# Expert weights of a one-core MoE layer: six transfers of 1 MB per slot in place of twelve of 512 KB

**Profiler page.** How to read it: one execution, slowest core, us unless ns; L and a number is a source line. 1 busy time by engine, 2 the same in 40 slices (tenths; PEclk the granted TensorE clock), 3 DMA queues, 4 the chain that set the end, 5 groups by cost and what they waited for, 6 DMA issues and landing times. The chain is left out here.

```text
span 2105.0 us, 33345 instructions
## 1 busy us (share of the span) xinstructions
PE 1945.0 (92%) x9745; PEld 1620.0 (77%) x9746; DVE 1210.4 (58%) x1588; ACT 951.8 (45%) x1290; POOL 386.4 (18%) x488
## 2 busy tenths in 40 slices
PE   7999999999999998999999928999999999999960
PEld 6788888888887986888888716888888888888850
DVE  4643543543542652444444455788967887877753
ACT  4422331331330542333333225678856777777643
POOL 2220320220220001111111121223212132131112
PEclk9999999999999999999999958999999999999985
DMA  4523313413432432222222128899999899998938
GB/s 155 180 76 125 114 61 137 120 60 132 129 101 103 152 120 94 89 80 80 80 80 80 61 112 326 298 337 378 379 340 337 293 356 341 337 381 292 306 82 332
DMA packets 183514, 401.83 MB, mean 191 GB/s; under 512 B 15706, under 2 KB 95106, under 8 KB 183444
## 3 DMA queue, kind: packets, MB, share of 16 engines
q1 hardware_dynamic: 167524, 348.34, 45.6%
q0 software_dynamic: 12928, 42.59, 8.0%
q10 hardware_dynamic: 2992, 9.96, 1.2%
HBM read 344.45 MB, written 56.39 MB: 190 GB/s over the span
## 5 line engine op out<-in xcount | busy, mean ns | idle before, releaser
L2183 DVE TENSOR_TENSOR moe_w_lo<-moe_raw,moe_w_hi 128x1024 fp32r<-128x1024 f32 x408 | 472.7, 1217 | 52.5 <-ACT moe_w_hi L2090 48.8
L2090 ACT ACTIVATE moe_w_hi<-moe_raw 128x1024 fp32r<-128x1024 f32 x408 | 404.9, 1052 | 66.0 <-PE moe_ps L1984 47.5
L426 ACT ACTIVATE w_hi<-w_raw 128x1024 fp32r<-128x1024 f32 x82 | 86.9, 1060 | 312.6 <-PE mix_ps L111 229.1
L109 PE MATMUL moe_ps<-moe_w_hi,moe_xT_hi_A 128*128 128x512 f32 x544 | 217.2, 399 | 1.6 <-DVE moe_xT_both_B L2215 1.5
L111 PE MATMUL moe_ps<-moe_w_hi,moe_xT_lo_A 128*128 128x512 f32 x544 | 213.6, 393 | 0.0
L110 PE MATMUL moe_ps<-moe_w_lo,moe_xT_hi_A 128*128 128x512 f32 x544 | 213.2, 392 | 0.0
L530 DVE TENSOR_TENSOR w_lo<-w_raw,w_hi 128x1024 fp32r<-128x1024 f32 x82 | 100.9, 1232 | 177.9 <-ACT w_hi L426 177.7
L109 PE MATMUL mix_ps<-hT_hi,w_hi 128*128 128x512 f32 x512 | 200.7, 392 | 2.3 <-issue 2.3
L110 PE MATMUL mix_ps<-hT_lo,w_hi 128*128 128x512 f32 x512 | 199.3, 389 | 0.0
L111 PE MATMUL mix_ps<-hT_hi,w_lo 128*128 128x512 f32 x512 | 199.2, 389 | 0.0
L109 PEld LDWEIGHTS moe_ps<-moe_w_hi,moe_xT_hi_A 128*128 128x128 f32 x544 | 103.2, 190 | 23.3 <-issue 2.1
(11 more groups left out here) (348 smaller groups left out, 4114.6 us busy)
## 6 DMA issues: line engine op xcount, KB each, us to landing
moe_raw<-in_w_gate_dram SPq DMA_DIRECT2D x136, 512.0 KB, 7.6
moe_raw<-in_w_up_dram SPq DMA_DIRECT2D x136, 512.0 KB, 8.9
moe_raw<-in_w_down_dram SPq DMA_DIRECT2D x136, 512.0 KB, 7.0
w_raw<-in_w_in_dram SPq DMA_DIRECT2D x78, 512.0 KB, 3.8
xres<-in_x_dram SPq DMA_DIRECT2D x16, 512.0 KB, 3.3
x<-xres SPq DMA_DIRECT2D x16, 512.0 KB, 2.6
xa<-x SPq DMA_DIRECT2D x16, 512.0 KB, 3.8
xb<-x SPq DMA_DIRECT2D x16, 512.0 KB, 4.6
```

The source lines that it names most:

```text
L109: pe.matmul(out, ahi, bhi, start=first, stop=False)
L426: act.activation(out, w_raw[:, u % 2], ACT.Copy).then_inc(hi_done, 1)
L2090: act.activation(w_hi[:, u], raw[:, b], ACT.Copy).then_inc(hi_done, 1)
L2183: dve.tensor_tensor(w_lo[:, u], raw[:, b], f32(w_hi[:, u]), ALU.subtract).then_inc(lo_done, 1)
```

**Starting point.**

| what | value |
|---|---|
| time, median of 3 | 2107.81 us |
| profiled execution: its own time, its span | 2106.73 us, 2105.0 us |
| PE busy, share of the span | 1945.0 us, 92% |
| DVE busy | 1210.4 us, 58% |
| ACT busy | 951.8 us, 45% |
| moved by DMA | 401.83 MB, mean 191 GB/s |
| raw weight loads of the experts | 3 x 136 issues of 512.0 KB; 7.6 (gate), 8.9 (up), 7.0 us (down) to landing |

**Task.**

```python
def hierarchical_moe(h, ...):                    # xt: 2048 x 1024
    ...                                          # top-1 of 4 groups, then top-2 of its 8 experts
    def expert_block(args):
        xb, e = args                             # w_gate, w_up: 32 x 1024 x 512; w_down: 32 x 512 x 1024
        return (jax.nn.silu(xb @ w_gate[e]) * (xb @ w_up[e])) @ w_down[e]
    ...
x = x + hierarchical_moe(rmsnorm(x, g_ffn[l]), ...)
return rmsnorm(x, g_final)
```

**Modification.** Two neighbouring units go in one transfer into two neighbouring raw buffers. SyncE waits until the second of the two buffers is free, then issues once. Both units arrive under the semaphore of the even buffer, on which ScalarE waits for either. The bytes and their layout in the buffers are the same.

```diff
+def gate_up_pair(ins, expert, u):
+
+    weight, j = ("w_gate", "w_up")[u // PAIRED], u % PAIRED
+    rows = ins[weight][0, bass.ds(expert, 1), 2 * P * j:2 * P * (j + 2), :]
+    return rows.rearrange("e (j p s) n -> (e p) j (s n)", j=2, s=2)
...
             def load_gu(expert, k, b):
-                sp.dma_start(raw[:, b], gate_up_source(ins, expert, k)).then_inc(raw_in[b], 16)
+                sp.dma_start(raw[:, b:b + 2], gate_up_pair(ins, expert, k)).then_inc(raw_in[b], 16)
...
                 with sp.If(goes_on == 1):
-                    for k in range(GU):
-                        wait_free(k)
+                    for k in range(0, GU, 2):
+                        wait_free(k + 1)
                         load_gu(following, k, staging(k))
                 with sp.Else():
 
-                    for k in range(GU):
-                        wait_free(k)
+                    for k in range(0, GU, 2):
+                        wait_free(k + 1)
                         sp.sem_inc(raw_in[staging(k)], 16)
-                for k in range(DN):
-                    wait_free(GU + k)
-                    sp.dma_start(raw[:, staging(GU + k)],
-                                 w_down[0, bass.ds(own, 1), k * P:(k + 1) * P, :].rearrange("e p n -> (e p) n")
-                                 ).then_inc(raw_in[staging(GU + k)], 16)
+                for k in range(0, DN, 2):
+                    wait_free(GU + k + 1)
+                    b = staging(GU + k)
+                    sp.dma_start(raw[:, b:b + 2],
+                                 w_down[0, bass.ds(own, 1), k * P:(k + 2) * P, :].rearrange("e (j p) n -> (e p) j n", p=P)
+                                 ).then_inc(raw_in[b], 16)
...
             def high(i, u):
                 b = staging(u)
-                act.wait_ge(raw_in[b], snap(act, arrived(i, u)))
+                act.wait_ge(raw_in[b - b % 2], snap(act, arrived(i, u)))
```

**After the run.** Run time stayed within half a per cent, up by 0.32%.

| | before | changed |
|---|---|---|
| time, median of 18 runs | 2106.78 us | 2113.56 us |
| lowest, highest | 2102.84, 2110.16 | 2109.31, 2116.80 |
| profiled span | 2105.0 us | 2112.0 us |

The ratio changed to before is 1.0032, 95% interval 1.0025 to 1.0039: slower by 0.32%, 6.8 us in the medians and 7.0 us in the two profiled spans.

What follows compares the result with a forecast made beforehand. The prediction took TensorE to bound the kernel. With 0 us for the removed issues and 0 us for the delay, the sum stayed at 2107.8 us; it predicted 2108 us, range 2103 to 2117 us.

Steps and rivals of the forecast that it cites:

- the likeliest case: Whole kernel: time within 0.2% of before, chance 0.67, against 0.12 for faster and 0.21 for slower.
- the sum: Whole kernel: 0 us for the removed issues and 0 us for the delay, giving 2107.8 us, unchanged.
- TensorE is the limit and there is little to win: Where the change acts: TensorE busy 100.00 and 98.78 of 100 us; its transfer waits, for gathered tokens, 4.2 and 2.9 us.
- The removed issues: SyncE: six fewer issues per slot, no byte less moved, worth 0 us on the path that sets the end.
- The even unit lands about 2.7 us later: Each pair's even unit: 1.2 us later issue, 1.5 us waiting for its neighbour; median landing 7.8 us becomes 10.5 us.
- A buffer has about 22 us between two uses: Raw buffers: 380 splits at 12 per slot in 700 us make a slot, and a buffer's reuse time, about 22 us.
- The longest landing: Raw buffer loads: the slowest, 19.5 us from issue to landing, would come to 22 us.
- The hi and lo units behind it hold another slot of weights: Between raw buffers and TensorE: another slot of weights is held before TensorE stalls, so the delay costs 0 us.
- The strongest way to slower: DMA queues: later issue empties them, no catching up without block B; 34 times 0.5 us, about 2125 us; slower had chance 0.21.

**Why the prediction was right or wrong.**

The main cause of the measured 6.8 us: in one run of six consecutive slots without a block B the DMA queues are the narrow place (share 1.03), and the change makes the even unit of each pair land later, mostly because it counts as arrived only with its neighbour. ScalarE's copy of gate-up unit 6 then waits for a transfer (2.25 and 2.90 us, nothing before), and silu stands behind it. The second of these reached TensorE, which waited 2.86 us for the product behind silu and then worked at a granted clock of 0.53 for 3.6 us. From silu 8 to silu 13 the kernel took 103.80 us in place of 99.20. A second, separate part, 2.4 us, lies at the entry of the experts.

- **The time.** The prediction was 2108 us, unchanged, range 2103 to 2117. The measured 2113.56 us lies in the range, but the likeliest case, within 0.2%, didn't come: the kernel is slower by 0.32% (0.25 to 0.39%). The range was wide enough; the sum had 0 us for both places where time was lost.
- **TensorE is the limit and there is little to win.** Right. Outside the entry and the one run of slots the sum didn't change: silu 13 to 33 took 454.94 us in both.
- **The removed issues are worth 0 us.** Right: no stretch became shorter. The Trainium skill's "DMA: Bandwidth & Descriptors", section "Bandwidth", has the rule to batch transfers to 1 MiB or more for 75% of peak. It brings nothing here: where the queues matter they already hold several 512 KB transfers, and from silu 8 to silu 12 the rates slot by slot were 358, 385, 375 and 370 GB/s with 512 KB and 361, 385, 375 and 370 GB/s with 1 MB.
- **The even unit lands about 2.7 us later, 1.2 us by later issue and 1.5 us by its neighbour.** The second part was of the right size: the median from issue to landing went from 7.8 us for a unit to 9.2 us for a pair. The first wasn't measured by itself. What each part cost, with loads of 512 KB in the run of slots (one profile each): a pair that only counts as arrived together 3.1 us (2108.54 us beside 2105.78), an even unit that is only issued later 0.7 us (2105.69 us beside 2105.78, not resolved), both together 4.15 us (2109.03 us beside 2105.23), of the change's 4.60 us.
- **A buffer has about 22 us between two uses.** Wrong for the slots that matter. 22 us is the mean over slots with and without block B; the slots of the run take 17.72 us. There the landing time in the kernel before grew from 10.5 to 15 us in two slots, the DMA share being over 1. The longest landing didn't grow to 22 us: it was 19.5 us before and 16.2 us after. That the slots had become longer by then is the likely reason; it wasn't tried.
- **The hi and lo units behind it hold another slot of weights before TensorE stalls, so the delay is worth 0 us.** This is the step that failed. It holds for the weights: TensorE never waited for them there. But ScalarE works in order, and in a slot without a block B silu stands between the copies; TensorE needs the product behind silu for its next transposes. A late raw unit so reaches TensorE through silu. TensorE had enough work in hand to cover the first late silu, but not the second, behind which came a slot with a block B. With silu moved ahead of the copy of unit 6 in both kernels, the change cost 1.27 us in that run in place of 4.60 us; the rest comes through the copies of units 0 to 5, which are still ahead of it (slot 11 took 20.02 us with the changed loads and 17.72 us with those of before).
- **What a stall costs.** The prediction had no term for the clock. Of the 4.60 us TensorE was idle for 3.05 us; the other 1.55 us are the same 473 matmuls at a lower granted clock, 0.53 in the 3.6 us just after the wait of 2.86 us.
- **The strongest way to slower, full queues that can't catch up in slots without a block B.** The place was named rightly, the mechanism in part. The queues weren't emptied: their share stayed at 1.03 and their rate as before, and later issue alone cost 0.7 us. Its size was set as half a microsecond in each of 34 slots, 17 us; it was 4.6 us, nearly all in slots 10 to 12. Stretches with a block B, 25 us and more, let the queues catch up: in the kernel before the gate loads issued from silu 10 to 11 took 15.5 us to land, those from silu 12 to 13 took 6.5 us. So it doesn't add up slot by slot.
- **What the prediction left out: the entry.** The rows that it was read from begin at 1300 us, while the first weight load of the experts is issued at 1262 us. TensorE waits there for the gather of the first block B, which is issued within 0.1 us of that load. With 1 MB loads it waited 6.97 us in place of 5.37; with the first slot's loads alone put back to 512 KB, 5.43. The Trainium skill's "DMA: Bandwidth & Descriptors", section "Queues, rings and completion order", says that each DMA engine takes turns between the queues that have work, packet by packet. No run here shows the turns themselves; the wait shows that this gather lands later beside the larger loads. Another 0.5 us lie between the gather and silu 0: TensorE was busy for 14.75 us in place of 14.23 with the same 57 matmuls, at a granted clock of 0.76 in place of 0.79, behind the longer wait. The last 0.3 us lie between silu 0 and silu 1. With the first slot's loads put back these stretches took 15.60 and 27.16 us, as before (15.75 and 27.17).

**What to carry to other kernels.**

Merging transfers saved nothing here, where several are already queued, and it makes the first half wait for the second. What delay a prefetch can bear was set by the shortest consecutive stages, not by their mean, and by the first thing that stands in order behind the wait on the engine that takes the data. Look at what that engine does next, and put what the bottleneck needs ahead of a wait that can come late.

**What the runs showed of the hardware that wasn't expected.**

The gather of 64 rows at the entry held TensorE for 5.30 to 5.66 us in the six kernels whose first loads are 512 KB, and for 6.97 us beside loads of 1 MB (6.62 us in the changed kernel with the sooner silu). Size and pace aren't told apart by this: SyncE issued the same 4 MB of gate and up in about 2.3 us with 1 MB loads and in 4.0 us with 512 KB. Later in the experts, where the queues are full in either kernel, the gathers took 7.7 to 7.8 us to land in the median in both.

A stall of TensorE cost more than its length: after the idle 2.86 us the granted clock was 0.53 for 3.6 us (half of the full clock in most of them, the level of 1.2 GHz), in a stretch where the kernel before kept 1.00. The kernel with 512 KB loads and joint arrival alone shows the same behind an idle time of 1.45 us: 0.50 from 1523 to 1525 us.
